# Beginning two output products beside the last attention units of a two-layer fp32 diffusion step

## The chip, the cores and the metric

The kernel runs on one core of one Trainium2 chip. The metric is device time in microseconds (us) of one launch. The engines are TensorE (PE in the profile), VectorE (DVE), ScalarE (ACT), GpSimd (POOL) and SyncE (SP, which here only issues loads). Each engine works through its own instructions in the order in which they were written, and waits on semaphores that the others raise.

## The reference, cut to what matters

384 tokens (128 of context, 256 latent), width 2048, two layers. Both layers end alike: the heads' output is multiplied by a gate and goes through an output matrix of 2048 x 2048.

```
# layer 0: group A (8 query heads, 2 kv heads) and group B (8 heads, neighbourhood)
o = concat([o_a, o_b]);  out0 = (o * silu(gate)) @ l0_w_out;  x = x + g0 * out0
# layer 1: latent attention, 16 heads, keys and values from a 512-wide latent
q = (rmsnorm(q_lat) @ w_q_b);  kv = ckv @ w_kv_b
o = softmax([q_nope q_rope] [k_nope k_rope]^T * scale) @ v
out1 = (o * silu(gate)) @ l1_w_out;  x = x + g1 * out1
y = rmsnorm(x) * final_norm
```

## The kernel before

**Products.** Every fp32 weight matrix is cut into chunks of 512 columns, and each chunk into 8 *slots* of 128 x 1024 values (two 128-row blocks of the contraction). A slot w is loaded by SP into a ring of 6 (`w_raw`), ScalarE rounds it to `w_hi` (`split_hi`, L833, a ring of 3), VectorE takes `w_raw - w_hi` as `w_lo` (`split_lo`, L1170). TensorE then does, for each of three token tiles and both row blocks, low x high, high x low and high x high (L425 to L427): 18 matmuls for a slot, 6 for one token tile of it. The semaphore `w_used` counts finished slots. It lets SP load six slots further on and ScalarE write `w_hi` three slots further on. The three tiles of a chunk add up in the banks `gemm0` to `gemm2`; a new chunk may begin in a bank when ScalarE has copied the old one out (semaphore `evac`).

**Attention units.** A unit n is one head and one token tile t = n mod 3. For t = 0 it has 128 keys, otherwise 384. TensorE turns the probabilities of unit n (`prob_turn`, L545, into the one bank `turned`), computes the scores of unit n+2 (L575, and L578 in layer 1) and multiplies the turned probabilities of unit n-1 by the values (`attend`, L593). VectorE goes unit by unit: `prob_copy(n)` (L1313) out of `turned`, `maximum(n+2)` (L1303 adds a bias, L1307), `output(n-1)` (L1325, L1329). The next `prob_turn` waits for the `prob_copy` before it (`t_free`), and `attend(n)` waits for `output(n-1)` (`o_done`). ScalarE does `exponent(n+2)` (L889). The last group of layer 0 (i = N_B-1) has 12 units; layer 1 has 8 pairs of heads, 6 units each.

**What stands beside the units.** In the earlier groups of layer 0, slots of the next chunk stand between the units (`beside`). In layer 1 the products that make the next pair's queries, keys and values do (`pair_product`). The last group of layer 0 and the last pair of layer 1 have nothing beside them. The gate of the last group comes out of `gemm0` to `gemm2` just then: ScalarE's `evacuate_gate` (L833, L882, two passes a tile), then VectorE's `finish_gate` (L1337) ahead of the first `output`.

**The output product.** `turned_chunk` begins after the last `output` of its layer: it turns `u` (the gated heads) block by block with TensorE into the banks `scores0`, `scores1`, `turned`, `attended`, ScalarE copies each to `act_hi`, VectorE subtracts to `act_lo` (L1344), and slots of the first chunk of the output matrix stand between the turns. Three more chunks follow. Meanwhile POOL loads gates, gains and the residual (`residual`, L1374).

The order is written out by hand, engine by engine.

Of the kernel before, what the change touches and what calls it, by code (L numbers as in the profile page):

```python
# [26 lines left out]
P = 128  # L27
D = 2048
KT = D // P
# [25 lines left out]
N_A, N_B, N_OUT, N_GATE, N_H = 2, 2, D // CH, D // CH, 4  # L55
LAST = 3
# [109 lines left out]
def build(nc, t_in, t_out):  # L166
    ctx = ExitStack()
    with ctx:
# [160 lines left out]

        def evac_of(pair, c):  # L330

            return pair + ((0, None, 1, None, 2, 3, 4, 5)[c])
# [59 lines left out]
        def _(pe):  # L392
# [17 lines left out]
            def chunk_slot(w, j, m, made=None, banks=G, depth=NT):  # L410
# [5 lines left out]
                for t in range(NT):  # L416
# [13 lines left out]
                last.then_inc(w_used, 1)  # L430
# [118 lines left out]
            def turn_out(x, parts, width=P, height=P):  # L549
                need(pe, x_free, x + 1 - len(BX))  # L550
                turn(BX[x % len(BX)], parts, width, height).then_inc(x_done, 1)
# [8 lines left out]
            def turned_chunk(x, w, m, made):  # L560

                for k in range(2 * KPS):
                    turn_out((x + k), token_blocks(u, k * P))
                for j in range(SPC):
                    chunk_slot((w + j), j, m, made)
                    for k in range(KPS * (j + 2), min(KPS * (j + 3), KT)):
                        turn_out((x + k), token_blocks(u, k * P))
# [101 lines left out]
            for i in range(N_B):  # L669
                w0, m = W_B + i * 4 * SPC, (M_B + i * 4 * NT)  # L670
                tau, n0 = (T_B + i * T_B_PER), (N_UB + i * UNITS)
                for j in range(3 * SPC):
                    if j == 3 * SPC - 1:
                        need(pe, t_free, tau + 2 * GROUP)
                        score(n0, 0, 0, 0)
# [8 lines left out]
                    if SPC + 1 <= j < SPC + 5:  # L684
# [4 lines left out]
                        turn_in(tau + (GROUP + h), [b[0], kcache[:, h * P:(h + 1) * P], b[1], b[2]])  # L689
                pe.wait_ge(vc_in, 16 * (i + 1))  # L690
# [6 lines left out]
                for n in range(UNITS):  # L697
# [5 lines left out]
                    for j in beside(n) if i < N_B - 1 else []:  # L703
                        chunk_slot((w0 + 3 * SPC + j), j, m + (3 * NT))
                attend_b(UNITS - 1)

            pe.wait_ge(o_done, N_UH)
            pe.wait_ge(t_free, T_H)
            turned_chunk(X_U0, W_O0, M_O0, (x_free, X_U0))
# [37 lines left out]
            def pair_product(g, c):  # L747
# [14 lines left out]
                bank_ = PAIR_BANKS[c % 4]  # L762
                if c < 4:
# [30 lines left out]
            def pair_attention(g, following):  # L794

                for n in range(PAIR_UNITS):
# [8 lines left out]
                    elif g.before is not None:  # L805
                        attend_pair(g.before, PAIR_UNITS - 1, at - 1)
                    if following is not None:
                        for c in range(8):
                            if load_step(c) == n:
                                pair_product(following, c)  # L810

# [10 lines left out]
            pe.wait_ge(o_done, N_UH + N_H * UNITS)  # L822
            pe.wait_ge(t_free, T_H + N_H * T_H_PER)
# [1111 lines left out]
```

## Time and profile before

| | us |
|---|---|
| median of 3 runs | 1422.16 (1421.96 to 1422.94) |
| profiled execution, its time | 1424.29 |
| profiled execution, its span | 1422.5 |
| mean granted clock of TensorE in it | 0.994 of full |
| PE busy, DVE busy, ACT busy | 1362.6, 613.0, 488.0 |

PE is busy 96% of the span, so the table says only that time can come from PE's remaining waits or from less PE work. Where these waits lie is read from the rows further down. A matmul's duration in a row is longer than its distance to the next one, because matmuls are pipelined: what one costs is read from start to start.

### The profile page before, as it was taken

To read this page: it belongs to the slowest core of one execution; us is meant where nothing else is said; L and a number is where in the kernel's file an instruction comes from. 1 tells how busy PE (TensorE), PEld (TensorE's weight loads), DVE (VectorE), ACT (ScalarE), POOL (GpSimd) and SP (SyncE) were. 2 spreads that over 40 slices of the span, in tenths; PEclk is the share of its full clock that TensorE was granted. 3 is DMA by queue.
4 is the path that set the end of the run, shared out by engine and by line. 5 is a ranking of instruction groups with operands and counts; after the bars stand their busy time and mean duration, and the time that the engine had idled before them with its cause. 6 is when DMAs were issued, how large, how long until landed. Compare 5 with 4: busy or idle time off the path is not lost.

```text
span 1422.5 us, 17523 instructions
## 1 busy us (share of the span) xinstructions
PE 1362.6 (96%) x7011; PEld 1065.1 (75%) x7011; DVE 613.0 (43%) x1018; ACT 488.0 (34%) x806; POOL 61.6 (4%) x81
## 2 busy tenths in 40 slices
PE   6999999999999999999999898999999999999995
PEld 2567667677777777767888787888788898878884
DVE  3345654553323542245434533333434444445444
ACT  4234233232222322233334743333333333324332
POOL 3000000001000010001000100000000000010000
PEclk9999999999999999999999999999999999999998
DMA  9998766767767257734555443344322222225552
GB/s 370 400 402 333 273 216 239 283 232 273 271 237 273 77 207 261 259 101 161 163 168 173 130 123 112 114 125 131 100 74 65 75 72 76 61 106 169 156 162 89
DMA packets 70753, 260.14 MB, mean 183 GB/s; under 512 B 8584, under 2 KB 8712, under 8 KB 69392
## 3 DMA queue, kind: packets, MB, share of 16 engines
q1 hardware_dynamic: 64944, 237.58, 48.6%
q0 software_dynamic: 5584, 21.37, 4.4%
q8 instruction: 56, 0.92, 0.3%
q14 instruction: 25, 0.20, 0.0%
q10 hardware_dynamic: 144, 0.07, 0.0%
HBM read 251.05 MB, written 7.93 MB: 182 GB/s over the span
## 4 chain that ended last, share of the span: by engine, by line
PE 90%; DVE 4%; issue 2%; DMA 2%; ACT 1%; POOL 0%; SPq 0%; DVEq 0%; ACTq 0%
PE gemm L425 18%; PE gemm L427 17%; PE gemm L426 17%; PE ada_bank L499 4%; PE attended L593 3%; PE scores L575 3%; PE gemm L397 3%; PE gemm L399 3%; PE gemm L398 3%; PE turned L545 3%; PE ada_bank L521 2%; PE scores L578 2%; DMA ada<-in_ada_all 2%; PE ada_bank L399 1%; PE ada_bank L398 1%
## 5 line engine op out<-in xcount | busy, mean ns | idle before, releaser
L1170 DVE TENSOR_TENSOR w_lo<-w_raw,w_hi 128x1024 fp32r<-128x1024 f32 x246 | 303.2, 1238 | 484.7 <-ACT w_hi L833 484.4
L425 PE MATMUL gemm<-w_hi,act_lo 128*128 128x512 f32 x1146 | 457.9, 400 | 5.5 <-DVE w_lo L1170 3.8
L427 PE MATMUL gemm<-w_hi,act_hi 128*128 128x512 f32 x1146 | 447.8, 391 | 0.0
L426 PE MATMUL gemm<-w_lo,act_hi 128*128 128x512 f32 x1146 | 447.4, 390 | 0.0
L833 ACT ACTIVATE w_hi<-w_raw 128x1024 fp32r<-128x1024 f32 x246 | 258.2, 1057 | 415.9 <-PE gemm L427 345.9
L425 PEld LDWEIGHTS gemm<-w_hi,act_lo 128*128 128x128 f32 x1146 | 215.7, 188 | 66.5 <-issue 18.6
L427 PEld LDWEIGHTS gemm<-w_hi,act_hi 128*128 128x128 f32 x1146 | 215.5, 188 | 46.4
L426 PEld LDWEIGHTS gemm<-w_lo,act_hi 128*128 128x128 f32 x1146 | 215.8, 188 | 42.7
L889 ACT ACTIVATE prob<-scores,nmax 128x384 f32<-128x384 f32 (+1 forms) x96 | 49.1, 511 | 222.1 <-DVE nmax L1307 175.1
L1313 DVE COPY probT<-turned 128x384 f32<-128x384 f32 (+1 forms) x96 | 44.6, 465 | 57.3 <-PE turned L545 57.0
L575 PE MATMUL scores<-kT,qT 128*128 128x384 f32 (+1 forms) x192 | 63.8, 417 | 0.0
L593 PEld LDWEIGHTS attended<-v,probT 128*128 128x128 f32 x336 | 46.2, 191 | 21.2 <-issue 10.2
L499 PE MATMUL ada_bank<-ada,silu_c 128*32 128x512 f32 x512 | 61.6, 598 | 0.0
L593 PE MATMUL attended<-v,probT 128*128 128x128 f32 x336 | 50.3, 278 | 6.6 <-DVE u L1329 6.2
L521 PE MATMUL ada_bank<-ada,silu_c 128*32 128x512 f32 x256 | 39.6, 629 | 14.5 <-DMA ada<-in_ada_all 14.5
L1307 DVE TENSOR_REDUCE nmax<-scores 128x1 f32<-128x384 f32 (+1 forms) x96 | 44.4, 463 | 16.8 <-PE scores L578 13.6
L545 PE MATMUL turned<-ident,prob 128*128 128x128 f32 x224 | 40.8, 275 | 6.0 <-ACT prob L889 2.4
L833 ACT ACTIVATE st<-gemm 128x512 f32<-128x512 f32 x36 | 21.5, 598 | 64.1 <-PE gemm L427 64.1
L545 PEld LDWEIGHTS turned<-ident,prob 128*128 128x128 f32 x224 | 27.8, 140 | 18.7 <-issue 12.1
L1329 DVE SCALAR_TENSOR_TENSOR u<-attended,rinv,u 128x128 f32<-128x128 f32 x96 | 33.6, 350 | 8.7 <-PE attended L593 3.2
L397 PE MATMUL gemm<-qn_hi,w_lo 128*128 128x384 f32 x96 | 34.4, 358 | 3.1 <-DVE krT L1606 3.1
L499 PEld LDWEIGHTS ada_bank<-ada,silu_c 128*32 128x32 f32 x512 | 13.4, 109 | 30.4 <-issue 30.4
(254 smaller groups left out, 1442.4 us busy)
## 6 DMA issues: line engine op xcount, KB each, us to landing
w_raw<-in_w_all SPq DMA_DIRECT2D x249, 512.0 KB, 3.6
ada<-in_ada_all SPq DMA_DIRECT2D x192, 512.0 KB, 7.5
gate_bc<-gate_scratch POOLq DMA_DIRECT2D x4, 1024.0 KB, 6.7
st<-x_scratch POOLq DMA_DIRECT2D x4, 768.0 KB, 4.8
x_scratch<-u POOLq DMA_DIRECT2D x3, 768.0 KB, 4.4
u<-in_x_sample SPq DMA_DIRECT2D x2, 1024.0 KB, 8.0
bias<-in_bias_all POOLq DMA_DIRECT2D x2, 1024.0 KB, 9.9
st<-in_x_sample POOLq DMA_DIRECT2D x4, 512.0 KB, 8.2
```

Source lines behind the costliest of these rows:

```text
L397: pe.matmul(out, alo, bhi, start=(n == 0), stop=False)
L398: pe.matmul(out, ahi, blo, start=False, stop=False)
L425: pe.matmul(bank_[:], alo, whi[:, kk], start=first, stop=False)
L426: pe.matmul(bank_[:], ahi, wlo[:, kk], start=False, stop=False)
L427: last = pe.matmul(bank_[:], ahi, whi[:, kk], start=False, stop=end)
L499: last = pe.matmul(AD[32 * g:32 * g + 32, :], silu_c[:, k, :], ada[:, r, gg * CH:(gg + 1) * CH], start=(k == 0), stop=(k == KT - 1), tile_ ...
L521: last = pe.matmul(AD[32 * g:32 * g + 32, :], silu_c[:, k, :], ada[:, at % ADA_RING, kk * CH:(kk + 1) * CH], start=(v == 0), stop=(v == 3) ...
L545: last = pe.transpose(bank_[0:width, n * height:(n + 1) * height], part, ident[0:height, 0:height])
L575: last = pe.matmul(s[:, 0:width], qT[:, h, t * P:(t + 1) * P], kT[:, kh, keys], start=True, stop=not latent)
L593: last = pe.matmul(out, probT[:, n % 2, b * P:(b + 1) * P], values(kt), start=(b == 0), stop=(b == len(tiles) - 1))
L833: copy = lambda out, in_, scale=1.0: act.activation(out, in_, ACT.Copy, scale=scale)
L1170: dve.tensor_tensor(w_lo[:, r, 0:width], w_raw[:, r, 0:width], hi_slot(w)[:, 0:width].bitcast(F32), ALU.subtract).then_inc(lo_ready, 1)
```

## The change

1. Twelve of the sixteen blocks of `u` (EARLY = 12) are turned earlier. In layer 0, two blocks after each of the slots 16 to 21 of the last group, in the gate chunk (`early_u0`). In layer 1, one block in each of the units 4 and 5 of the pairs 1 to 6 (`early_u1`), through `gemm0` and `gemm1` and not through the four banks (`bank_of`).
2. The first chunk of each output product is begun beside the last units, one token tile of a slot after each unit (`out_tile`): 12 pieces, four slots, in layer 0; 6 pieces, two slots, in layer 1. Its weights are split by ScalarE and VectorE in every third unit, from unit 0 on.
3. `finish_turned_chunk` takes the place of `turned_chunk`: one more slot, then the wait for the last outputs, the four last blocks, and the other slots.

```diff
+EARLY = 12
+        def early_u0(j):
+            k = 2 * (j - 2 * SPC)
+            return [k, k + 1] if 0 <= k < EARLY else []
+        def early_u1(g, n):
+            if 0 < g.index < 2 * N_H - 1 and n in (4, 5):
+                return [2 * (g.index - 1) + n - 4]
+            return []
# TensorE
+            def out_tile(x, w, m, piece):
+                j = piece // NT
+                chunk_slot(w + j, j, m, (x_free, x), tiles=[piece % NT])
+            def finish_turned_chunk(x, w, m, first, o_all, t_all):
+                chunk_slot(w + first, first, m, (x_free, x))
+                pe.wait_ge(o_done, o_all)
+                pe.wait_ge(t_free, t_all)
+                for k in range(EARLY, KT):
+                    turn_out(x + k, token_blocks(u, k * P))
+                for j in range(first + 1, SPC):
+                    chunk_slot(w + j, j, m, (x_free, x))
...
+                    if i == N_B - 1 and early_u0(j):
+                        pe.wait_ge(o_done, n0)
+                        pe.wait_ge(t_free, tau + 2 * GROUP)
+                        for k in early_u0(j):
+                            turn_out(X_U0 + k, token_blocks(u, k * P))
...
-                    for j in beside(n) if i < N_B - 1 else []:
-                        chunk_slot((w0 + 3 * SPC + j), j, m + (3 * NT))
+                    if i == N_B - 1:
+                        out_tile(X_U0, W_O0, M_O0, n)
...
+                    for k in early_u1(g, n):
+                        pe.wait_ge(o_done, g.n)
+                        pe.wait_ge(evac, evac_of(following.m, n) + 1)
+                        turn_out(X_U1 + k, token_blocks(u, k * P))
# ScalarE, in the last group of layer 0 (the last pair of layer 1 alike, with W_O1)
+                    if i == N_B - 1 and n % NT == 0:
+                        split_hi(W_O0 + 2 + n // NT)
# VectorE, behind output(n - 1) of the same unit
+                    if i == N_B - 1 and n % NT == 0:
+                        split_lo(W_O0 + 2 + n // NT)
```

**TensorE, start of the last group's units in layer 0.** `gemm` with `act_hi`, `act_lo` is a chunk slot. Before:

```order
L545 MATMUL turned<-ident,prob 128x128 [waits t_free,p_ready,vc_in]
L575 MATMUL scores<-kT,qT 128x384 [waits p_ready]
L545 MATMUL turned<-ident,prob 128x128 [waits t_free,p_ready]
L545 MATMUL turned<-ident,prob 128x128 x2
L575 MATMUL scores<-kT,qT 128x128 [waits p_ready]
L593 MATMUL attended<-v_67,probT 128x128 [waits o_done,t_free]
```

Of the change, the same place:

```order
L564 MATMUL turned<-ident,prob 128x128 [waits t_free,p_ready,vc_in]
L600 MATMUL scores<-kT,qT 128x384 [waits p_ready]
L443 MATMUL gemm<-w_hi,act_lo 128x512 [waits evac,x_free,lo_ready]
L444 MATMUL gemm<-w_lo,act_hi 128x512
L445 MATMUL gemm<-w_hi,act_hi 128x512
L443 MATMUL gemm<-w_hi,act_lo 128x512
L444 MATMUL gemm<-w_lo,act_hi 128x512
L445 MATMUL gemm<-w_hi,act_hi 128x512
L564 MATMUL turned<-ident,prob 128x128 [waits t_free,p_ready]
L564 MATMUL turned<-ident,prob 128x128 x2
L600 MATMUL scores<-kT,qT 128x128 [waits p_ready]
L618 MATMUL attended<-v_67,probT 128x128 [waits o_done,t_free]
```

Six matmuls of a piece now stand behind unit 0's score, with a wait for the gate's evacuation.

**VectorE, the same place.** Before, from `prob_copy(0)` to `output(0)`:

```order
L1313 COPY probT<-turned 128x128 [waits t_done,pv_done]
L1303 TENSOR_TENSOR scores<-scores,bias 128x256 [waits p_ready,s_done]
L1307 TENSOR_REDUCE nmax<-scores 128x1 [waits v_own]
L1313 COPY probT<-turned 128x384 [waits t_done,pv_done]
L1307 TENSOR_REDUCE nmax<-scores 128x1 [waits p_ready,s_done]
L1337 SCALAR_TENSOR_TENSOR u<-st,u 128x512 [waits evac] x3
L1325 RECIPROCAL rinv<-rsum 128x1 [waits p_ready,gate_done]
L1329 SCALAR_TENSOR_TENSOR u<-attended,rinv,u 128x128 [waits pv_done,v_own]
```

Of the change:

```order
L1362 COPY probT<-turned 128x128 [waits t_done,pv_done]
L1352 TENSOR_TENSOR scores<-scores,bias 128x256 [waits p_ready,s_done]
L1356 TENSOR_REDUCE nmax<-scores 128x1 [waits v_own]
L1219 TENSOR_TENSOR w_lo<-w_raw,w_hi 128x1024 [waits hi_ready]
L1362 COPY probT<-turned 128x384 [waits t_done,pv_done]
L1356 TENSOR_REDUCE nmax<-scores 128x1 [waits p_ready,s_done]
L1386 SCALAR_TENSOR_TENSOR u<-st,u 128x512 [waits evac] x3
L1374 RECIPROCAL rinv<-rsum 128x1 [waits p_ready,gate_done]
L1378 SCALAR_TENSOR_TENSOR u<-attended,rinv,u 128x128 [waits pv_done,v_own]
```

A `w_lo`, which waits for ScalarE, now stands ahead of the second `prob_copy`. On ScalarE the matching `w_hi` stands behind the gate's last pass; before, an exponent stood there.

**TensorE, unit 4 of pair 1 in layer 1**, where `gemm` with `ckv` is the next pair's product. Of the change (before, the two rows with `ident,u` are not there):

```order
L600 MATMUL scores<-kT,qT 128x128 [waits p_ready,rope_ready,evac]
L603 MATMUL scores<-krT,st 128x128
L618 MATMUL attended<-v_67,probT 128x128 [waits o_done,t_free]
L564 MATMUL gemm<-ident,u 128x128 [waits x_free,evac,o_done]
L564 MATMUL gemm<-ident,u 128x128 x2
L415 MATMUL gemm<-w_hi,ckv_lo 128x256 [waits evac,lo_ready]
```

Three transposes came in between `attend` and the product.

## Rows read from the trace of the kernel before

**Rows 1.** The page's first part: busy time, share, instructions of each engine.

```profile
PE 1362.6 (96%) x7011; PEld 1065.1 (75%) x7011; DVE 613.0 (43%) x1018; ACT 488.0 (34%) x806; POOL 61.6 (4%) x81
```

**Rows 2.** Stretches: length, busy of PE, PEld, DVE, ACT, POOL; PEclk, DMA share, GB/s.

```profile
628.31:653.95 25.64, 19.30 (x118) 13.87 (x116) 21.08 (x60) 9.55 (x28) 1.99 (x4) 1.00 0.09 27
1255.44:1271.54 16.10, 12.80 (x79) 9.63 (x77) 9.58 (x28) 5.65 (x14) 1.17 (x2) 1.00 0.12 35
```

**Rows 3.** PE's timeline, last group of layer 0: start, us, instruction, idle before.

```profile
628.31 0.27 PE L545 MATMUL turned<-ident,prob 128*128 128x128 f32 x1
628.42 0.81 PE L575 MATMUL scores<-kT,qT 128*128 128x384 f32 x2
...
634.53 0.91 PE L593 MATMUL attended<-v,probT 128*128 128x128 f32 x6 [2.15 <-DVE u L1329]
...
638.43 0.52 PE L545 MATMUL turned<-ident,prob 128*128 128x128 f32 x3
638.78 0.81 PE L575 MATMUL scores<-kT,qT 128*128 128x384 f32 x2
639.43 0.83 PE L593 MATMUL attended<-v,probT 128*128 128x128 f32 x6
640.10 0.27 PE L545 MATMUL turned<-ident,prob 128*128 128x128 f32 x1
...
653.95 0.47 PE L425 MATMUL gemm<-w_hi,act_lo 128*128 128x512 f32 x1 [0.70 <-issue]
...
658.15 0.82 PE L545 MATMUL scores<-ident,u 128*128 128x128 f32 x6
658.73 0.47 PE L425 MATMUL gemm<-w_hi,act_lo 128*128 128x512 f32 x1
...
690.84 0.93 PE L545 MATMUL scores<-ident,rows 128*128 128x128 f32 x7
```

**Rows 4.** DVE's timeline, the same group.

```profile
628.07 1.23 DVE L1170 TENSOR_TENSOR w_lo<-w_raw,w_hi 128x1024 fp32r<-128x1024 f32 x1 [2.66 <-ACT w_hi L833]
...
630.34 0.55 DVE L1313 COPY probT<-turned 128x384 f32<-128x384 f32 x1
...
631.01 0.68 DVE L1337 SCALAR_TENSOR_TENSOR u<-st,u 128x512 f32<-128x512 f32 x1
...
634.03 0.35 DVE L1329 SCALAR_TENSOR_TENSOR u<-attended,rinv,u 128x128 f32<-128x128 f32 x1
...
651.31 0.35 DVE L1329 SCALAR_TENSOR_TENSOR u<-attended,rinv,u 128x128 f32<-128x128 f32 x1 [1.09 <-PE attended L593]
```

**Rows 5.** ACT's timeline, the same group.

```profile
626.97 1.07 ACT L833 ACTIVATE w_hi<-w_raw 128x1024 fp32r<-128x1024 f32 x1
...
630.46 0.58 ACT L889 ACTIVATE prob<-scores,nmax 128x384 f32<-128x384 f32 x1 [2.42 <-DVE nmax L1307]
...
632.46 0.62 ACT L882 ACTIVATE st<-gemm 128x512 f32<-128x512 f32 x1
```

**Rows 6.** PE's timeline, last pair of layer 1.

```profile
1258.78 0.52 PE L545 MATMUL turned<-ident,prob 128*128 128x128 f32 x3 [1.11 <-DVE probT L1313]
```

**Rows 7.** DVE's and ACT's timelines, last pair of layer 1.

```profile
1257.21 1.22 DVE L1170 TENSOR_TENSOR w_lo<-w_raw,w_hi 128x1024 fp32r<-128x1024 f32 x1 [4.03 <-ACT w_hi L833]
...
1259.13 0.58 ACT L889 ACTIVATE prob<-scores,nmax 128x384 f32<-128x384 f32 x1 [1.96 <-DVE nmax L1307]
```

**Rows 8.** POOL's load of the first residual, and its median landing (DMA issues).

```profile
659.82 0.74 POOL L1794 DMA_DIRECT2D st<-in_x_sample  x1
...
st<-in_x_sample POOLq DMA_DIRECT2D x4, 512.0 KB, 8.2
```

**Rows 9.** PE's timeline after a long wait in layer 1, and the stretch there.

```profile
887.72 0.50 PE L425 MATMUL gemm<-w_hi,act_lo 128*128 128x512 f32 x1 [3.37 <-DVE w_lo L1170]
...
888.00:892.00 4.00, 4.00 (x12) 3.14 (x12) 1.94 (x2) 0.00 (x0) 0.00 (x0) 0.59 0.22 73
```

**Rows 10.** A stretch of 100 us among the pairs, columns as in Rows 2.

```profile
1100.00:1200.00 100.00, 100.00 (x620) 89.51 (x619) 43.57 (x98) 35.70 (x73) 0.00 (x0) 1.00 0.23 69
```

More of the change, by code:

```diff
@@ L408, in split_views, with chunk_slot @@
                         w_lo[:, w % RAW_RING, :].rearrange("p (k n) -> p k n", k=k))
-            def chunk_slot(w, j, m, made=None, banks=G, depth=NT):
+            def chunk_slot(w, j, m, made=None, banks=G, depth=NT, tiles=range(NT)):
                 need(pe, lo_ready, w + 1)
@@ L415, in chunk_slot @@
                 whi, wlo = split_views(w, KPS)
-                for t in range(NT):
+                for t in tiles:
                     if j == 0 and depth is not None:
@@ L550, in turn_out @@
                 need(pe, x_free, x + 1 - len(BX))
[L551 removed]
+                turn(bank_of(x), parts, width, height).then_inc(x_done, 1)
             def turn_in(tau, parts):
@@ L762, in pair_product @@
                 bank_ = PAIR_BANKS[c % 4]
+                if c < 2 and g.index >= 3:
+                    pe.wait_ge(x_free, X_U1 + 2 * (g.index - 3) + c + 1)
                 if c < 4:
@@ L862, in turned_high @@
                 need(act, x_done, x + 1)
-                copy(out, BX[x % len(BX)][:, 0:width]).then_inc(xhi, 1)
+                copy(out, bank_of(x)[:, 0:width]).then_inc(xhi, 1)
             def tile_done(m, w, t):
@@ L997, in _ @@
                     split_hi(w + 2)
+                    if i == N_B - 1:
+                        for k in early_u0(j):
+                            turned_high(X_U0 + k, act_hi[:, k, :], TOK)
                 exponent(n0 + 2, 2)
@@ L1343, in turned_low, with low_block, finish_turned_chunk @@
                 dve.wait_ge(xhi, high_at + 1)
-                dve.tensor_tensor(out, BX[x % 4][:, 0:width], hi.bitcast(F32), ALU.subtract)\
+                dve.tensor_tensor(out, bank_of(x)[:, 0:width], hi.bitcast(F32), ALU.subtract)\
                     .then_inc(x_free, 1)
-            def turned_chunk(x, xh, w):
-                for k in range(2 * KPS):
-                    turned_low(x + k, act_hi[:, k, :], act_lo[:, k, :], TOK, xh + k)
-                for j in range(SPC):
-                    for k in range(KPS * (j + 2), min(KPS * (j + 3), KT)):
-                        turned_low(x + k, act_hi[:, k, :], act_lo[:, k, :], TOK, xh + k)
+            def low_block(x, xh, k):
+                turned_low(x + k, act_hi[:, k, :], act_lo[:, k, :], TOK, xh + k)
+            def finish_turned_chunk(x, xh, w, first):
+                split_lo(w + first + 2)
+                for k in range(EARLY, KT):
+                    low_block(x, xh, k)
+                for j in range(first + 1, SPC):
                     split_lo(w + j + 2)
@@ L1498, in _ @@
                     split_lo(W_B + i * 4 * SPC + j + 2)
+                    if i == N_B - 1:
+                        for k in early_u0(j):
+                            low_block(X_U0, XH_U0, k)
                 for n in range(UNITS):
@@ L1633, in pair_attention @@
                         pair_output(g.before, PAIR_UNITS - 1)
+                    for k in early_u1(g, n):
+                        low_block(X_U1, XH_U1, k)
+                    if following is None and n % NT == 0:
+                        split_lo(W_O1 + 2 + n // NT)
                     for c in range(8):
```

52 lines of the change are left out of this document (29 added, 23 removed).

## The prediction, made before the changed kernel was run

> **What bounds the kernel now.** I read the page's first part, then the stretches of the two attention ends, then the timelines of PE, DVE and ACT there. PE is busy 96% of the span and DVE 43% [rows 1], so only PE's waits or PE's work can give time, and the change takes no work away: it moves 12 of 16 blocks and 4 + 2 slots. What it can win is PE's idle time between the start of the last units and the first matmul of the output product. Both stretches are in [rows 2]: 25.64 us in layer 0, 16.10 us in layer 1. "Busy" there counts overlapping matmuls, so I price the work from start to start [rows 3]: three transposes 638.78 - 638.43 = 0.35 (0.11 each), a 384-key score 0.65, an `attend` of six 0.67 (the 128-key ones a third: 0.22), a slot of 18 matmuls 658.15 - 653.95 = 4.20 with its entry or some 4.1 without, so a piece of six 1.37; six transposes 0.58.
>
> - Layer 0: 28 transposes of probabilities 3.05; seven scores at 0.65 and three at 0.22, 5.2; eight `attend` at 0.67 and four at 0.22, 6.2; twelve transposes of the first four blocks 1.3. Sum 15.8. Idle: 25.64 - 15.8 = 9.8 us. The waits shown are of this kind: 2.15 for `output(0)`, 0.70 for the first blocks' `act_lo` [rows 3], 1.09 on DVE's side for the last `attend` [rows 4].
> - Layer 1: 14 transposes 1.5; the scores of units 2 to 5, twice as long for the rotary part, 1.3 x 3 + 0.45 = 4.3; seven `attend` (the pair before left its last), five at 0.67 and two at 0.22, 3.8; the four blocks 1.3. Sum 10.95. Idle: 16.10 - 10.95 = 5.15 us, of it 1.11 at the first `prob_copy` [rows 6].
>
> So 15.0 us would be the gain if nothing waited afterwards.
>
> **What the change adds: new waits in layer 0.** I replay the units with these prices, in the old trace's times (everything is 3.9 us later in fact, 36 transposes in the gate chunk at 0.11, which leave the output chunk again: zero in the sum). `prob_turn(0)` 628.31, score(2) to 629.07, piece 0 to 630.43, `prob_turn(1)`, score(3), `attend(0)` to 631.20.
> (a) Piece 1 needs the gate's second tile out of `gemm1`: ScalarE does exponent(2) from 630.46 to 631.04, then four passes over two gate tiles, (632.46 - 631.04) / 3 = 0.47 apart, the last to 633.08 [rows 5]; the first tile is out at 631.04 + 0.47 + 0.62 = 632.13. With 0.12 for the signal piece 1 starts at 632.25: wait 1.05.
> (b) VectorE now has `split_lo` of slot 2 between `maximum(2)` and `prob_copy(1)`, and it needs ScalarE's `w_hi`, which stands behind both gate tiles: 632.94 + 1.07 [rows 5] = 634.0. `w_lo` takes 1.23 [rows 4], to 635.3; `prob_copy(1)`, which ran at 630.34, ends near 635.75. `prob_turn(2)` was free to start at 633.65 and starts at 635.9: wait 2.25.
> (c) Behind it stand `finish_gate` and `output(0)`, from 631.01 to 634.38 before, 3.4 us with waits for the gate's tiles in between [rows 4]. The tiles are out by now, which leaves three passes of some 0.65 and 0.6 for reciprocal and output, 2.55: from 635.85 to 638.4. `attend(1)` could start at 636.9 and starts at 638.55, where before it started at 634.53 [rows 3]: wait 1.65.
> (d) From there a head takes 3.8 us of attention and 4.1 of pieces on PE. VectorE has (21.08 - 1.2 for `w_lo` - 2.0 for the gate - 2.2 for four blocks) / 4 = 3.9 us [rows 2] and one `split_lo` of 1.2, which is less. But in units 3, 6 and 9 `split_lo` waits for exponent and `w_hi`. From the end of a score to exponent's start it is 630.46 - 629.07 = 1.4 us [rows 3, 5]; then exponent 0.6, `w_hi` 1.07, `w_lo` 1.2, `prob_copy` 0.5: 4.8. PE has `attend` 0.67, piece 1.37, `prob_turn` 0.35, a short score 0.22, a short `attend` 0.22 and piece 1.37 in between: 4.2. Wait 0.6, twice; the last time no score is left and I take 0.9. Sum 2.1.
> Waits after: 1.05 + 2.25 + 1.65 + 2.1 = 7.05. Layer 0 gains 9.8 - 7.05 = 2.75 us.
>
> **Layer 1.** There is no gate to finish. VectorE's `w_lo` of slot 1 starts at 1257.21, so `prob_copy(0)` comes at 1258.35; exponent(2) starts at 1259.13 [rows 7], and now `w_hi` runs to 1260.8, `w_lo` to 1262.0, `prob_copy(1)` to 1262.5. PE, with pieces 0 and 1, is at `prob_turn(2)` at 1261.3 and waits 1.35. The old wait of 1.11 [rows 6] is covered by piece 0. Unit 3's `split_lo` makes `prob_turn(5)` and `attend(4)` wait 0.45 + 0.15. Waits after 1.95; gain 5.15 - 1.95 = 3.2 us. The slot that stands ahead of the wait for the last outputs, 4.1 us, hides the last `output` in both layers.
>
> **Costed at nothing.** The 12 early blocks of layer 1: each puts 0.35 us of PE work into a pair and takes it out of the chunk. Their copy and subtraction stand behind `output` in units in which PE has a product of the next pair ahead; VectorE is 44% and ScalarE 36% busy among the pairs and PE never idle [rows 10], and VectorE waits 4.03 us there ahead of a `w_lo` [rows 7]. Without that cover they would cost about 1 us each. In layer 0 they follow slots exactly as they did in the output chunk. The change of kind between slots and transposes: a slot with its entry takes 4.20, at most 0.1 more than without [rows 3], and six transposes before it 0.58, less than 6 x 0.11, so a border costs about nothing. 18 new ones at 0.1 each would be 1.8 us, an upper bound. Queues: POOL's loads start with the last `output`, so the residual now lands closer to its use. It landed at 659.82 + 8.2 = 668.0, 16.4 us after the last `output` [rows 8, 4]; the chunk now ends some 17.5 us after it. VectorE would block there, but two slots (8.2 us) are already split ahead: up to about 4 us of delay cost nothing. SP's loads start earlier, at a DMA share of 0.09 [rows 2].
>
> **Sum.** 2.75 + 3.2 = 5.95, so 6.0 us. Against the profiled span of 1422.5 that is 1416.5. The execution's own time is 1424.29, 1.8 above its span, and the median of the runs is 1422.16: the forecast is 1422.16 - 6.0 = 1416.2, or -0.42%.
>
> **Bounds.** From above the gain is 15.0 (1407.2). From below, the waits of (b) and (c) once more (3.9) leave 2.1 (1420.1).
>
> **The rivals.**
> - *The waits are short.* If `finish_gate` and the first split overlap better than in my replay, (a) to (d) shrink to about a third: 3 us of waits in both layers together, gain 12, time 1410.2. For it: PE's work in the stretch is 31 us against some 26 on DVE. Against it: the order on DVE is fixed, and each price in (b) is a row. Chance 0.12.
> - *TensorE's clock falls.* After a wait of 3.37 us PE's matmuls ran in a stretch of 4 us at a mean granted clock of 0.59, partly at the lower level of 1.2 GHz [rows 9]: 4 x 0.41 = 1.6 us lost. In (b) and (c) PE is idle 3.9 of the 4.9 us from 633.65 to 638.55, with 1 us of transposes and scores between. Before, 2.15 us there cost no clock (PEclk 1.00) [rows 2]. If it falls once the time is 1417.8. Chance 0.18. If it falls at each head's wait too, four times, it is 1416.2 + 6.4 = 1422.6, no gain. Chance 0.03; the waits of (d) are shorter than waits that cost no clock before. The Trainium skill (TensorE: Matmul & The Clock Gate, "HAM oscillation") says that a kernel whose matmuls come in bursts with long waits between them has the array throttled again in each wait; by that rule it would be the second of these. The trace agrees for the long wait only.
> - *Layer 0 gains nothing.* `prob_copy` is late in every head by more than I count, since each `split_lo` waits for two ScalarE instructions; 0.9 us more in each of three heads eats the 2.75. Left: layer 1's 3.2, time 1419.0. Chance 0.12.
> - *Slower: the pairs pay.* Each early block makes VectorE wait for ScalarE between `output` and the next `prob_copy`; with ScalarE's copy and VectorE's subtraction on PE's path, priced as passes of the same size, 0.58 [rows 5] and 0.55 [rows 4], 12 blocks cost 12 x 1.13 = 13.6 us, time 1429.8. It decides from 0.5 us per block. Against: [rows 10]. Chance 0.05.
>
> **How the numbers follow.** The forecast itself (gain 4.5 to 8) has 0.5 (its own range 1414.2 to 1417.7). What a measurement of this kernel can tell from no change is about 0.2%, 2.8 us. Faster by more than that: 0.5 + 0.12 + 0.18 + half of layer 0's rival, 0.06, = 0.86. Within: the other half and the four falls, 0.09. Slower: 0.05. The range reaches from the short waits past the clock's single fall to layer 0 gaining nothing: 1410 to 1420. It leaves out the four falls, the paying pairs and a gain near the upper bound.
>
> **What the changed profile would show.** PE in the last group of layer 0: waits of 1 us for ACT `st`, 2.2 for DVE `probT`, 1.6 for DVE `u`, then half a microsecond to one in every head; from the first unit to the chunk's end 59.7 us with 3.9 of it moved ahead, against 690.84 - 628.31 = 62.5 before [rows 3]. In layer 1 one wait of 1.35 for `probT`. No PE wait among the pairs, no wait at L1374's successor. I am wrong if the first `prob_copy` isn't late (then faster), or if PE shows waits in the pairs or a clock below 1 near the gate's end (then slower).

## The result, and the profile after the change

| | before | changed |
|---|---|---|
| median of 20 runs | 1424.31 us (1421.15 to 1427.46) | 1420.25 us (1417.24 to 1423.48) |
| profiled execution, span | 1422.5 us | 1420.5 us |
| profiled execution, its own time | 1424.29 us | 1422.24 us |

The ratio is 0.997, its 95% interval 0.9961 to 0.9978: the change makes the kernel 4.3 us faster (0.0030 x 1424.31), between 3.1 and 5.6. The forecast was 6.0 us. The measured 1420.25 lies 4.05 us above the forecast 1416.2 and 0.25 us above the range. Of the 4.05, 2.15 us are the base: the first three runs of the kernel before had their median at 1422.16, all twenty at 1424.31. The other 1.9 us are gain that did not come, and they are the subject of what follows. The gain of 4.3 us is also below the 4.5 to 8 us in which the prediction put it.

The page's first part reads as before, as [rows 1] would lead one to expect: the same instructions, and no engine with other work.

```profile
PE 1362.9 (96%) x7011; PEld 1066.5 (75%) x7011; DVE 614.1 (43%) x1018; ACT 487.5 (34%) x806; POOL 61.8 (4%) x81
```

TensorE's timeline of the last group of layer 0 in the changed kernel answers to [rows 3]. Columns: start, us, instruction, idle time before it and who ended it. L443 to L445 are the three products of a slot, L564 the transposes, L600 the scores, L618 `attend`.

```profile
632.17 0.27 PE L564 MATMUL turned<-ident,prob 128*128 128x128 f32 x1
...
636.12 0.47 PE L443 MATMUL gemm<-w_hi,act_lo 128*128 128x512 f32 x1 [0.87 <-ACT st L923]
...
639.77 0.52 PE L564 MATMUL turned<-ident,prob 128*128 128x128 f32 x3 [2.02 <-DVE probT L1362]
...
642.36 1.62 PE L618 MATMUL attended<-v,probT 128*128 128x128 f32 x6 [1.42 <-DVE u L1378]
643.63 0.77 PE L443 MATMUL gemm<-w_hi,act_lo 128*128 128x512 f32 x1
...
646.55 1.40 PE L600 MATMUL scores<-kT,qT 128*128 128x384 f32 x2
647.79 0.83 PE L618 MATMUL attended<-v,probT 128*128 128x128 f32 x6
...
652.54 0.52 PE L564 MATMUL turned<-ident,prob 128*128 128x128 f32 x3 [0.34 <-DVE probT L1362]
...
661.11 0.52 PE L564 MATMUL turned<-ident,prob 128*128 128x128 f32 x3 [0.37 <-DVE probT L1362]
...
669.68 0.52 PE L564 MATMUL turned<-ident,prob 128*128 128x128 f32 x3 [0.57 <-DVE probT L1362]
...
690.66 1.04 PE L564 MATMUL scores<-ident,rows 128*128 128x128 f32 x8
```

The waits stand where the replay put them. What it did not have are the durations behind the third: `attend` 1.62 us instead of 0.91, and then scores 1.40 instead of 0.81. The granted clock shows it; 8 us of the two kernels' own traces (length, busy of PE, PEld, DVE, ACT, POOL, PEclk, DMA share, GB/s), first the kernel before:

```profile
640.00:648.00 8.00, 7.04 (x44) 5.06 (x42) 7.55 (x25) 3.14 (x10) 0.00 (x0) 1.00 0.01 2
```

and the changed kernel:

```profile
640.00:648.00 8.00, 6.58 (x22) 4.74 (x21) 4.23 (x12) 0.99 (x4) 0.00 (x0) 0.57 0.09 12
```

VectorE's timeline of the changed kernel, which answers to [rows 4], shows why the second wait is there: the split of the weights waits for ScalarE, and the copy of probabilities stands behind it.

```profile
637.93 1.23 DVE L1219 TENSOR_TENSOR w_lo<-w_raw,w_hi 128x1024 fp32r<-128x1024 f32 x1 [3.64 <-ACT w_hi L874]
639.08 0.55 DVE L1362 COPY probT<-turned 128x384 f32<-128x384 f32 x1
...
639.74 1.88 DVE L1386 SCALAR_TENSOR_TENSOR u<-st,u 128x512 f32<-128x512 f32 x3
...
641.86 0.35 DVE L1378 SCALAR_TENSOR_TENSOR u<-attended,rinv,u 128x128 f32<-128x128 f32 x1
...
694.60 1.89 DVE L1425 TENSOR_TENSOR st<-st,gate_bc 128x512 f32<-128x512 f32 x3 [0.61 <-DMA st<-in_x_sample]
```

ScalarE's, which answers to [rows 5]: exponent, the last of the gate's passes, and only then `w_hi`.

```profile
634.33 0.58 ACT L930 ACTIVATE prob<-scores,nmax 128x384 f32<-128x384 f32 x1 [2.42 <-DVE nmax L1356]
...
636.34 0.62 ACT L923 ACTIVATE st<-gemm 128x512 f32<-128x512 f32 x1
636.82 1.09 ACT L874 ACTIVATE w_hi<-w_raw 128x1024 fp32r<-128x1024 f32 x1
```

In the last pair of layer 1 one wait is left of the size of [rows 6], and a small one behind it.

```profile
1260.51 0.27 PE L564 MATMUL turned<-ident,prob 128*128 128x128 f32 x1
...
1267.70 0.52 PE L564 MATMUL turned<-ident,prob 128*128 128x128 f32 x3 [1.07 <-DVE probT L1362]
...
1277.21 0.52 PE L564 MATMUL turned<-ident,prob 128*128 128x128 f32 x3 [0.25 <-DVE probT L1362]
```

The stretch of 100 us among the pairs, earlier in time, has PE at 100.00 as in [rows 10].

```profile
1100.00:1200.00 100.00, 100.00 (x624) 89.06 (x624) 45.91 (x102) 37.78 (x80) 0.00 (x0) 1.00 0.22 65
```

**Layer 0's balance.** It is measured from the first unit's transpose to the matmul behind the long wait of layer 1, the one of [rows 9]: 887.72 - 628.31 = 259.41 us before. In the changed kernel that matmul is

```profile
887.61 0.80 PE L443 MATMUL gemm<-w_hi,act_lo 128*128 128x512 f32 x1 [3.37 <-DVE w_lo L1219]
```

and 887.61 - 632.17 = 255.44; with the 3.9 us of transposes moved ahead of it that is 259.37. Layer 0 gained 0.04 us in this execution, where 2.75 were forecast. From the first unit to the chunk's end it took 690.66 - 632.17 = 58.49 us, where the forecast's 59.7 comes to 55.8 without the moved blocks. (With the clock held up, in an experiment below, it takes 55.95.) I call the length from the first unit to the matmul behind the long wait, with 3.93 us added where the blocks are moved, the *balance* below.

**Layer 1's balance**, from the last pair's first unit to SP's last output, is 1411.49 - 1255.44 [rows 2] = 156.05 before, and 1409.46 - 1260.51 = 148.95 after, 152.88 with the moved blocks: 3.17 us, where 3.2 were forecast. The last row of SP in the kernel before:

```profile
1411.49 1.19 SPq L388 DMA_DIRECT2D out_y_sample<-u  x1
```

and in the changed kernel:

```profile
1409.46 1.20 SPq L406 DMA_DIRECT2D out_y_sample<-u  x1
```

A second reading needs no correction for moved blocks, as it begins ahead of the pairs in which they now stand: from the wait at the start of the first pair's units, here before and then changed, to the last output. I call it layer 1's *stretch* below.

```profile
1043.65 0.33 PE L545 MATMUL turned<-ident,prob 128*128 128x128 f32 x1 [1.84 <-ACT prob L889]
```

```profile
1044.83 0.33 PE L564 MATMUL turned<-ident,prob 128*128 128x128 f32 x1 [1.85 <-ACT prob L930]
```

It is 1411.49 - 1043.65 = 367.84 us before and 1409.46 - 1044.83 = 364.63 after, a gain of 3.21. In the eight profiled executions with the changed layer 1 it is 364.61 to 364.65 us.

### The profile page after: what moved, and what is told of

Same layout as the page of the kernel before. It is cut to its first block, busy times and chain, and to the rows that moved or that the text cites. A ratio compares the mean times of both kernels' runs of the same rounds, so it can differ in the third digit from the quotient of the medians.

```text
span 1420.5 us, 17559 instructions
## 1 busy us (share of the span) xinstructions
PE 1362.9 (96%) x7011; PEld 1066.5 (75%) x7011; DVE 614.1 (43%) x1018; ACT 487.5 (34%) x806; POOL 61.8 (4%) x81
## 4 chain that ended last, share of the span: by engine, by line
PE 90%; DVE 4%; issue 2%; DMA 2%; ACT 2%; POOL 0%; SPq 0%; DVEq 0%; ACTq 0%
PE gemm L443 18%; PE gemm L445 17%; PE gemm L444 17%; PE ada_bank L518 4%; PE attended L618 3%; PE scores L600 3%; PE gemm L415 3%; PE gemm L417 3%; PE gemm L416 3%; PE turned L564 3%; PE ada_bank L540 2%; PE scores L603 2%; DMA ada<-in_ada_all 2%; PE ada_bank L417 1%; PE ada_bank L416 1%
## 5 line engine op out<-in xcount | busy, mean ns | idle before, releaser
L443 PE MATMUL gemm<-w_hi,act_lo 128*128 128x512 f32 x1146 | 460.6, 402 | 5.0 <-DVE w_lo L1219 3.8
L445 PE MATMUL gemm<-w_hi,act_hi 128*128 128x512 f32 x1146 | 448.8, 392 | 0.0
L443 PEld LDWEIGHTS gemm<-w_hi,act_lo 128*128 128x128 f32 x1146 | 216.3, 189 | 64.0 <-issue 16.1
L445 PEld LDWEIGHTS gemm<-w_hi,act_hi 128*128 128x128 f32 x1146 | 216.0, 189 | 46.9
L600 PE MATMUL scores<-kT,qT 128*128 128x384 f32 (+1 forms) x192 | 64.4, 421 | 0.0
L618 PEld LDWEIGHTS attended<-v,probT 128*128 128x128 f32 x336 | 47.4, 194 | 15.8 <-issue 4.4
L540 PE MATMUL ada_bank<-ada,silu_c 128*32 128x512 f32 x256 | 39.2, 618 | 14.8 <-DMA ada<-in_ada_all 14.8
L618 PE MATMUL attended<-v,probT 128*128 128x128 f32 x336 | 50.4, 279 | 3.0 <-DVE u L1378 3.0
L564 PE MATMUL turned<-ident,prob 128*128 128x128 f32 x224 | 40.9, 276 | 8.4 <-DVE probT L1362 5.0
L564 PEld LDWEIGHTS turned<-ident,prob 128*128 128x128 f32 x224 | 28.2, 140 | 22.9 <-issue 16.0
```

What stands on the lines that cost most here:

```text
L443: pe.matmul(bank_[:], alo, whi[:, kk], start=first, stop=False)
L445: last = pe.matmul(bank_[:], ahi, whi[:, kk], start=False, stop=end)
L540: last = pe.matmul(AD[32 * g:32 * g + 32, :], silu_c[:, k, :], ada[:, at % ADA_RING, kk * CH:(kk + 1) * CH], start=(v == 0), stop=(v == 3) ...
L564: last = pe.transpose(bank_[0:width, n * height:(n + 1) * height], part, ident[0:height, 0:height])
L600: last = pe.matmul(s[:, 0:width], qT[:, h, t * P:(t + 1) * P], kT[:, kh, keys], start=True, stop=not latent)
L618: last = pe.matmul(out, probT[:, n % 2, b * P:(b + 1) * P], values(kt), start=(b == 0), stop=(b == len(tiles) - 1))
```

## The experiments

The theory, called C: the replay of the waits is right, and the clock, falling behind waits (b) and (c), costs the rest. The rivals: the early blocks among the pairs cost time; the splits cost the same wherever they stand; the fall is chance. A gain is given with the interval of its ratio; each kernel's batch timed the kernel before anew.

**Layer 0's part alone (l0_only), and layer 1's part alone (l1_only).** In the first, the early blocks, pieces and early splits of layer 1 are taken out; in the second those of layer 0. The cut for layer 1, the other is alike:

```diff
-                return [2 * (g.index - 1) + n - 4]
+                return []
...
-                        out_tile(X_U1, W_O1, M_O1, n)
...
-                    if following is None and n % NT == 0:
-                        split_hi(W_O1 + 2 + n // NT)
...
-            finish_turned_chunk(X_U1, W_O1, M_O1, PAIR_UNITS // NT, N_UH + N_H * UNITS, T_H + N_H * T_H_PER)
+            turned_chunk(X_U1, W_O1, M_O1, (x_free, X_U1))
```

> The change in layer 0 alone: its 12 early blocks and 12 pieces; layer 1 is as before. Theory C (the clock): the units of layer 0 wait as forecast, and TensorE's clock falls behind the waits at the gate's end, which costs 2.6 us, so this gains 0 to 1 us. Rival P (the pairs pay): layer 0 gains its 2.75 us, and what is missing in the whole change is lost by the early blocks among the pairs of layer 1.

Measured: 1425.1 us against 1426.37, ratio 0.9994 (0.9983 to 1.0005), 0.9 us faster by the ratio and not to be told from nothing. The granted clock of 640:648 is 0.57 again, and `attend` takes 1.62 us.

> The change in layer 1 alone: its 12 early blocks in pairs 1 to 6 and 6 pieces beside the last pair; layer 0 is as before. Theory C: 3.2 us faster than before, as forecast, and no clock below full in layer 0's last group. Rival P: about 1.3 us faster, since the pairs lose 2 us.

Measured: 1422.07 us, ratio 0.9977 (0.9966 to 0.9987), 3.3 us faster. The pairs don't pay; layer 1 gives what was forecast, and the missing time is layer 0's. The two parts, 0.9 and 3.3 us, add up to the whole change's 4.3. Its trace held a surprise. Its layer 0 is in the old order, and there the clock fell too, behind the old wait of 2.15 us, which [rows 3] show without a fall:

```profile
634.89 1.20 PE L627 MATMUL attended<-v,probT 128*128 128x128 f32 x6 [2.15 <-DVE u L1395]
635.89 0.42 PE L564 MATMUL turned<-ident,prob 128*128 128x128 f32 x1
636.10 1.49 PE L609 MATMUL scores<-kT,qT 128*128 128x384 f32 x2
637.38 1.49 PE L627 MATMUL attended<-v,probT 128*128 128x128 f32 x6
```

Balance 889.27 - 628.66 = 260.61, so this fall costs 1.2 us. The expectation of theory C, no clock below full here, is missed: the old order can fall as well.

**Both waits filled (fill).** Nine and six matmuls of 512 columns go into a bank that nothing reads then (`AD`); the output is unchanged.

```diff
+                def filler(count):
+                    for _ in range(count):
+                        pe.matmul(AD[:], act_hi[:, 0, 0:P], hi_slot(W_O0)[:, 0:CH], start=True, stop=True)
+
                 for n in range(UNITS):
+                    if i == N_B - 1 and n == 2:
+                        pe.wait_ge(rows_free, ROWS_0 + 4)
+                        filler(9)
                     prob_turn(n0 + n, n % NT, tau + (2 * GROUP + n))
...
+                    if i == N_B - 1 and n == 2:
+                        filler(6)
```

> The whole change, and TensorE does 9 matmuls of 512 columns ahead of the third unit's turn and 6 behind its score, into a bank that nobody reads. They stand in its two waits of 2.2 and 1.6 us (9 take 2.0, 6 take 1.4) and add nothing to the result. Theory C: the waits of the other engines stay, the clock stays at full, and the time is 2.6 us below the changed kernel's, about 6 us below before. Rival (the slow matmuls behind the waits have another cause, such as the other engines' traffic): no gain over the changed kernel, or a loss by what of the 15 matmuls doesn't fit.

Measured: 1418.22 us, ratio 0.9953 (0.9937 to 0.9968), 6.7 us faster. TensorE's timeline:

```profile
637.94 2.20 PE L731 MATMUL ada_bank<-w_hi,act_hi 128*128 128x512 f32 x9
640.12 0.52 PE L564 MATMUL turned<-ident,prob 128*128 128x128 f32 x3
640.48 0.81 PE L600 MATMUL scores<-kT,qT 128*128 128x384 f32 x2
640.83 1.84 PE L731 MATMUL ada_bank<-w_hi,act_hi 128*128 128x512 f32 x6
642.71 0.91 PE L618 MATMUL attended<-v,probT 128*128 128x128 f32 x6
```

`attend` starts as late as in the changed kernel, since VectorE is as late, but takes 0.91 us and not 1.62 (the clock of 640:648 is 1.00). Balance 885.42 - 632.52 + 3.93 = 256.83: layer 0 gains 2.58 us. That is the forecast's 2.75, once the clock stays up.

**Only one of them filled.** The same kernel with `filler(0)` in the second place (fill_b), or with nothing in the first, neither fillers nor the wait ahead of them (fill_c).

> The changed kernel with the nine filler matmuls only, in the 2.26 us wait ahead of unit 2's turned probabilities; the 1.6 us wait of the attended product stays empty. The output is unchanged. Theory C2 (the two waits together, with about 1 us of work between them, bring the clock down; one alone does not in most executions): the clock stays full in 640:648 and the time is that of the kernel with both filled, 6 to 7 us below the kernel before. Rival W1 (the wait just ahead of the slow stretch, the 1.6 us one, brings it down by itself): clock at 0.5 to 0.7 as in the changed kernel, 3.5 to 5 us below.

> The changed kernel with six filler matmuls only in the 1.6 us wait of unit 2's attended product; the 2.26 us wait stays empty. The output is unchanged. Theory C2 (both waits are needed): clock full in most executions, 6 to 7 us below the kernel before. Rival W2 (the 2.26 us wait is enough): the clock falls behind it at 640, the fillers run at half speed and cost time of their own, 2.5 to 5 us below.

Measured: 1419.28 us, ratio 0.9957 (0.9943 to 0.9971), 6.1 us faster, and 1419.09 us, ratio 0.996 (0.9946 to 0.9975), 5.7 us faster, where rival W2 had 2.5 to 5. The intervals overlap and decide nothing; the traces do. With wait (b) filled, 640:648 is at full clock and the balance is 256.77, as with both filled. With only (c) filled:

```profile
640.16 0.52 PE L564 MATMUL turned<-ident,prob 128*128 128x128 f32 x3 [2.04 <-DVE probT L1370]
640.52 0.85 PE L600 MATMUL scores<-kT,qT 128*128 128x384 f32 x2
640.87 3.06 PE L731 MATMUL ada_bank<-w_hi,act_hi 128*128 128x512 f32 x6
643.73 1.23 PE L618 MATMUL attended<-v,probT 128*128 128x128 f32 x6
```

The six fillers take 3.06 us instead of 1.84 and the balance is 258.73. The clock is back sooner than in the changed kernel: the matmuls behind this `attend` run at full speed, and 640:648 has a mean of 0.79. So my C2, that the two waits together do it, falls: wait (b), some 2 us of idle, is enough (rival W2), in one execution of each kernel.

**`w_hi` ahead of the gate (hi_first).** On ScalarE the split of the first such slot moves ahead of exponent(2) and the gate's four passes.

```diff
+                if i == N_B - 1:
+                    split_hi(W_O0 + 2)
                 exponent(n0 + 2, 2)
                 evacuate_gate(m + (2 * NT), w, i * CH + N_A * CH, [1, 2])
...
-                    if i == N_B - 1 and n % NT == 0:
+                    if i == N_B - 1 and n % NT == 0 and n > 0:
                         split_hi(W_O0 + 2 + n // NT)
```

> The whole change, with one ScalarE instruction moved: the w_hi of slot 2 in layer 0 ahead of exponent(2) and the gate's passes, where ScalarE idles 2.4 us. VectorE's order is the same. Theory C with the replay: w_lo of slot 2 runs right behind maximum(2), the third prob_turn no longer waits, output(0) comes 3.7 us earlier, the clock doesn't fall: 3.6 + 2.6 = 6 us below the changed kernel, 9 to 10 below before. Rival (VectorE's order is what makes the wait, not ScalarE's): waits shrink by at most 1 us and the clock falls all the same, 4 to 5 us below before.

Measured: 1415.86 us, ratio 0.993 (0.9912 to 0.9948), 10.0 us faster. Both waits of unit 2 are gone, and the clock of 640:648 is 1.00:

```profile
637.97 0.49 PE L564 MATMUL turned<-ident,prob 128*128 128x128 f32 x3
638.29 0.81 PE L600 MATMUL scores<-kT,qT 128*128 128x384 f32 x2
639.01 0.91 PE L618 MATMUL attended<-v,probT 128*128 128x128 f32 x6
```

Balance 881.73 - 632.55 + 3.93 = 253.11, a gain of 6.30: 2.58 and (b) + (c), 3.9 by the replay, would make 6.5.

**The splits one unit later (unit1_both), and both together (short_units).** `n % NT == 0` becomes `n % NT == 1` in the four lines that call `split_hi` and `split_lo` (layers 0 and 1, ScalarE and VectorE), so that they stand beside the 128-key exponent. short_units keeps hi_first for the first slot and does this for the rest.

```diff
-                    if i == N_B - 1 and n % NT == 0:
+                    if i == N_B - 1 and n % NT == 1:
                         split_hi(W_O0 + 2 + n // NT)
...
-                    if following is None and n % NT == 0:
+                    if following is None and n % NT == 1:
                         split_hi(W_O1 + 2 + n // NT)
```

> The splits of the weight slots (w_hi on ScalarE, w_lo on VectorE) of both layers stand one unit later: behind units 1, 4, 7, 10 in layer 0 and 1, 4 in layer 1, where the exponent is that of the short keys, instead of behind units 0, 3, 6, 9. Theory C (TensorE waits for work queued ahead of probabilities, and the clock falls behind the two long waits of unit 2): split_lo of slot 2 no longer stands ahead of the copy of probabilities that unit 2's turn waits for, so the 2.26 us wait is gone and the 1.6 us one of the attended product with it; the clock stays full (granted clock above 0.95 in 640:648), the 0.5 to 0.9 us waits of units 5, 8, 11 shrink to below 0.3, layer 1's 1.35 us wait too. Gain over the kernel before 9 to 12 us (1412 to 1415 where the kernel before has 1424). Rival Q (the splits cost the same wherever they stand, since ScalarE and VectorE are the bound of the units): the waits move by a unit with sizes within 0.3 us of the old ones, and the gain stays at 4 to 6 us.

> The first slot of layer 0 is split on ScalarE ahead of the third exponent (as in hi_first, 10.0 us below the kernel before), the other three of layer 0 behind units 4, 7, 10 and layer 1's behind units 1 and 4. Theory C: the two long waits of unit 2 stay away as in hi_first, and the 0.5, 0.5, 0.9 us of units 5, 8, 11 and the 1.35 us of layer 1 go too: 2 to 3 us more than hi_first, so 11.5 to 13.5 us below the kernel before. Rival Q (the splits cost the same wherever they stand): the same as hi_first within 1 us.

Measured: 1410.25 us against 1425.5, ratio 0.9896 (0.9882 to 0.991), 14.8 us faster; and 1411.49 us, ratio 0.99 (0.9884 to 0.9915), 14.3 us faster. Both gained more than the top of the expected ranges, by 2.8 and 0.8 us, and they are not told apart. VectorE's order in unit1_both, which answers to the changed kernel's above:

```profile
634.85 0.56 DVE L1362 COPY probT<-turned 128x384 f32<-128x384 f32 x1 [0.62 <-PE turned L564]
...
635.52 2.09 DVE L1386 SCALAR_TENSOR_TENSOR u<-st,u 128x512 f32<-128x512 f32 x3
...
637.84 0.35 DVE L1378 SCALAR_TENSOR_TENSOR u<-attended,rinv,u 128x128 f32<-128x128 f32 x1
638.21 1.23 DVE L1219 TENSOR_TENSOR w_lo<-w_raw,w_hi 128x1024 fp32r<-128x1024 f32 x1
```

The copy comes at 634.85 instead of 639.08, and `w_lo` follows `output(0)`. From 640 on TensorE shows no wait in the last units of layer 0, and none in the last pair of layer 1. Balances 251.37 (879.55 - 632.11 + 3.93) and 251.31: layer 0 gains 8.0 of the 9.8 us of idle time that the prediction counted, and wait (a), 1.0 us, is still there. Layer 1's stretch is 1396.93 - 1034.16 = 362.77, a gain of 5.07 where the prediction had 5.15 us of idle time: 13.1 in all. The median of unit1_both shows 1.7 above that. In the profiled executions the part between the two readings, from the long wait of layer 1 to the start of the stretch, is 154.61 us here, 155.93 before, and 156.95 in short_units, where nothing in it was changed. These differences come from the clock behind two long waits there (the last section has them), so what the medians show above 13.1 isn't shown to be the edit's.

**The early blocks alone (blocks_only).** No piece and no early split in the units; the blocks turned early stay.

```diff
-            finish_turned_chunk(X_U0, W_O0, M_O0, UNITS // NT, N_UH, T_H)
+            finish_turned_chunk(X_U0, W_O0, M_O0, 0, N_UH, T_H)
...
-                        out_tile(X_U1, W_O1, M_O1, n)
```

> Only the early head blocks of both layers (in the gate chunk and among the pairs) are kept; all pieces of the output products stand in the chunk behind the last unit as before. Theory C: the early blocks cost what they save, one for one, and the idle time at the last units stays but for the turned blocks that no longer end in a wait: 0 to 2.5 us below the kernel before, and no clock fall that the change brings. Rival P (blocks among the pairs put waits there): 3 us or more slower than the kernel before. Rival R (the blocks are where the gain comes from, the pieces add nothing): 4 to 5 us below.

Measured: 1421.6 us, ratio 0.9973 (0.9962 to 0.9984), 3.8 us faster, 2.3 to 5.4. I had expected 0 to 2.5. What the trace shows is that the two waits at the end of each layer, 0.51 and 0.70 us of idle time, are covered by the slot that now stands ahead of them. From start to start they are longer: before, the last six-matmul `attend` of layer 0 starts 1.42 us ahead of the first block's transposes, of which it needs 0.67, and these start 2.23 us ahead of the slot, of which twelve transposes need 1.3; that is 0.75 and 0.93, 1.7 us in each layer. Layer 1's stretch agrees: 366.00 us, a gain of 1.84. The balance of layer 0 is 258.82, a gain of 0.6 with the clock down behind the 2.15 us wait (0.81 in 640:648); with the 1.2 us that such a fall cost in l1_only that is 1.8 as well. Twice 1.8 is 3.6, against a measured 3.8, close to rival R. So this part alone brings nearly as much as the whole change, by the slot that it lets stand ahead of the last wait; the pieces add 1.4 us in layer 1 and, placed as they are, next to nothing in layer 0. Blocks among the pairs cost no time.

**The same two kernels again.** One execution of the kernel before, two of the changed one.

> The kernel before once more, for its profile alone: does its clock fall in the last units of layer 0 (window 628:648)? In the first profile it did not (its longest wait there is about 2 us), in the layer-1-only kernel, whose layer 0 is in the same order, it did behind a 2.15 us wait. Theory C in its strict form (the old order never falls there): granted clock above 0.95. The other reading (the old order is near the point of falling, and it falls in part of the executions): 0.6 to 0.8 for some us in this one or in others.

> The changed kernel once more, for its profile: two executions of its layer 0 so far (its own, and the kernel with layer 0's part alone) both showed the clock at half in 640:648. Theory C (the fall is what costs the change 2.6 us in a typical execution): again 0.5 to 0.7 there. The other reading (it falls by chance in part of the executions, as in the old order): full clock in this one or the next, with a time near 1417.5.

> As the one before, a second time: clock 0.5 to 0.7 in 640:648 by theory C; full clock and a time near 1417.5 if the fall is a matter of chance.

The kernel before: 1426.97 us, no fall in these units, balance 259.57. The changed one: 1420.88 and 1417.51 us, and a fall in both. The granted clock of 640:648 is 0.79 in the first, where 0.5 to 0.7 was expected, since only `attend` and what stands behind it ran slowly, and 0.58 in the second, shown here:

```profile
639.93 0.87 PE L564 MATMUL turned<-ident,prob 128*128 128x128 f32 x3 [2.04 <-DVE probT L1362]
640.60 1.49 PE L600 MATMUL scores<-kT,qT 128*128 128x384 f32 x2
642.52 1.62 PE L618 MATMUL attended<-v,probT 128*128 128x128 f32 x6 [0.43 <-DVE u L1378]
```

It was not the lucky execution without a fall that I had guessed behind 1417.5: the fall came right behind wait (b), with the transposes (0.87 us instead of 0.52), and was partly hidden, since wait (c) shrank from 1.42 to 0.43. What made this execution short stands elsewhere: from the long wait of layer 1 to the start of layer 1's stretch it took 153.00 us, the changed kernel's first execution 157.22. The balances are

| layer 0 | balance, us | gain, us | clock behind the waits |
|---|---|---|---|
| before, twice | 259.41, 259.57 | | full, full |
| old order in l1_only | 260.61 | -1.20 | fell |
| old order, early blocks | 258.82 | 0.59 | fell |
| changed, three times | 259.37, 258.94, 258.71 | 0.04, 0.47, 0.70 | fell, fell, fell |
| layer 0's part alone | 259.15 | 0.26 | fell |
| only (c) filled | 258.73 | 0.68 | fell |
| only (b), both filled | 256.77, 256.83 | 2.64, 2.58 | full, full |
| hi_first | 253.11 | 6.30 | full |
| unit1_both, short_units | 251.37, 251.31 | 8.04, 8.10 | full, full |

All five executions with wait (b) as the change has it fell; of four in the old order of the units two fell. The five balances are 1.9 to 2.6 us above the filled ones, but in two of them not all of that is the clock. In the second execution of the changed kernel VectorE waits 1.13 us for the residual, its next `w_lo` is late, and TensorE waits for it:

```profile
694.40 1.90 DVE L1425 TENSOR_TENSOR st<-st,gate_bc 128x512 f32<-128x512 f32 x3 [1.13 <-DMA st<-in_x_sample]
```

```profile
699.42 0.50 PE L443 MATMUL gemm<-w_hi,act_lo 128*128 128x512 f32 x1 [0.25 <-DVE w_lo L1219]
```

From the transposes of `rows` to the long wait it then takes 197.49 us, and 197.55 in the kernel with only (c) filled (VectorE waits 1.18 us there), against 196.95 in the first execution. Up to the transposes of `rows`, where the chunk ends, the fall alone cost 2.54, 1.57 and 1.94 us in the three executions of the changed kernel, 2.38 in l0_only and 1.30 with only (c) filled, all against the kernel with both filled (688.47 - 632.52 = 55.95 us).

## Why the prediction was wrong

- *Idle time before*, 9.8 and 5.15 us: borne out by unit1_both, which wins 8.0 of the first with wait (a) of 1.0 still there, and 5.07 of the second.
- *The replay of layer 0's waits*: right in place, cause and size. By start to start, (a) is 1.03 us (forecast 1.05), (b) 2.18 (2.25), (c) 1.58 (1.65), (d) 0.51, 0.54 and 0.86 with a small wait behind the last (0.6, 0.6, 0.9). Sum 6.7 against 7.05. The rows show less idle than that, since the matmul ahead of a wait ends later than its successor could have started.
- *What failed is the step from these waits to the gain*, "Layer 0 gains 9.8 - 7.05 = 2.75 us". It prices TensorE's work behind the waits at the old durations, at full clock. The clock fell to half behind (b) or (c) in all three executions, and of the 2.75 us 0.04 to 0.70 were left. With the clock held up by fillers 2.58 came. The mechanism stood among the rivals, as a clock that falls once, with 0.18 and 1.6 us. It was the likely case, not the rival, and its price was 1.6 to 2.5, on average 2.0: the first execution takes 5.43 us from `attend` at 642.36 to the `attend` at 647.79, the filled kernel 2.89 (642.71 to 645.60) for the same instructions.
- *Why I underrated it*: the 2.15 us wait of [rows 3] had cost no clock, and I took that for a property of such waits. It was one execution. In two of four the same wait brings a fall. The Trainium skill (TensorE: Matmul & The Clock Gate, "HAM oscillation") says that matmuls in bursts between long waits see the array throttled again and again. The traces agree in part: behind wait (b), 2.0 us of idle, the clock fell in five of five executions, behind the 2.15 us of the old order in two of four. The waits of 0.3 to 0.6 us in the later heads are not long ones, and nothing of the kind shows behind them: the clock of 648:692 is 1.00, and the rival with four falls did not come.
- *Layer 1*, 3.2 us: right, 3.17 by the balance, 3.21 by the stretch, 3.3 by the kernel with that part alone. Its wait of 1.35 was 1.24 by starts, where the row shows 1.07 us of idle.
- *Costed at nothing*: early blocks among the pairs, right, no wait of PE there and 100.00 us busy. Borders between kinds, right within 0.5 us: 9.8 less the 6.7 of waits as measured is 3.1, and the filled kernel gained 2.58. The residual, not quite: the prediction said that up to about 4 us of its delay cost nothing and that VectorE would not wait there. VectorE waits 0.61 us for its landing at 694.60, and PE doesn't wait; in the second execution VectorE waits 1.13 us, and it costs PE 0.54 us (197.49 - 196.95). So the room was some 0.6 us of VectorE's waiting, not 4.
- *The base*: forecasts went from 1422.16, a median of three runs close together. Twenty give 1424.31. With that base the forecast's 6.0 us would have given 1418.3.

The sum, corrected: 6.0 less 2.0, the mean price of the fall in the three executions, less 0.2 for the residual (0.54 us in one of three), plus half of 1.2 us, which the old order loses in part of its executions: 4.4, against a measured 4.3. The terms rest on three and four executions, so that the agreement is partly luck.

## What to carry to other kernels

Whoever moves work of ScalarE and VectorE into attention units asks for each new piece what it stands ahead of: a split in the unit before, ahead of the copy of probabilities, cost some 10 us here that the same split one unit later did not (14.8 less 4.3 by the medians, with the clock's fall in it). Idle columns understate a wait: what it costs is read from start to start, 1.7 us here where the columns add up to 1.2. A wait of TensorE of about 2 us is priced with its own length and a possible stretch at 1.2 GHz behind it, some 2 us here; behind the waits of 0.3 to 1.4 us in these units, where none of 2 us stood ahead, the clock stayed full. One profile without a fall doesn't show that the clock is safe, and three runs close together don't show the median.

## What the runs showed of the hardware that I had not expected

- The same wait in the same order of instructions (2.15 us in layer 0) is followed by a full clock in one execution and by half of it, 1.2 GHz, in another. So it is at the long wait of layer 1 too: behind 3.37 us of idle the changed kernel ran 13 matmuls of the next product at the lower level in one execution, and in another none. The first, and then the one without:

```profile
888.00:892.00 4.00, 4.00 (x10) 3.08 (x10) 1.83 (x2) 0.00 (x0) 0.00 (x0) 0.50 0.19 64
```

```profile
888.00:892.00 4.00, 4.00 (x19) 3.30 (x18) 1.34 (x2) 0.39 (x1) 0.00 (x0) 1.00 0.06 16
```

A matmul of 512 columns then starts 0.43 us after the one before and not 0.23, so 13 of them are 2.6 us. A third such place stands behind a wait of 3.1 us at 1016 to 1020. The part that holds these two places, from the matmul behind the first to the start of layer 1's stretch, takes 153.00 to 157.42 us in the fourteen profiled executions, and layer 1's stretch behind it agrees within 0.05 us wherever layer 1 is the same. With the fall in layer 0 this gives a spread of the size seen between runs of one kernel, 6 us from the fastest to the slowest.
- Fillers of 512 columns in a wait, into a bank that nobody reads, held the clock at no cost in time in both executions that had them in wait (b), here the one with both waits filled: `attend` started 10.19 us after the first unit with them (642.71 - 632.52) and 10.19 us without (642.36 - 632.17).
- A fall can be partly hidden: at half speed TensorE reaches the next wait later, and the wait is shorter by that much (0.43 for 1.42 us).
